# Compressing the second token chunk in four groups, and its keys ahead of all values

### What does this kernel compute?

```python
px = _split_proj(hx @ w_in)          # px[4]: 256 wide, px[5]: 128 wide, px[6]: 32 wide
pc = _split_proj(hc @ w_in)
...
def _mla_q(cq, q_norm_g, w_uq):
    q = _rms_norm(cq, q_norm_g) @ w_uq
...
def _mla_kv(ckv, kv_norm_g, w_ukv):
    kv = _rms_norm(ckv, kv_norm_g) @ w_ukv      # keys 64 and values 64 per head, 8 heads
...
kr_x = _axial_rope(px[6], rope_tables)
...
s = jnp.einsum('bqhd,bkhd->bhqk', qn, kn) + jnp.einsum('bqhd,bkd->bhqk', qr, kr)
p = jax.nn.softmax(s.astype(jnp.float32) * scale, axis=-1).astype(v.dtype)
return jnp.einsum('bhqk,bkhd->bqhd', p, v)
```

### Which lines change?

The compression of chunk 2 is cut into groups and interleaved with the four query products of chunk 1. The order of the up products becomes: keys 0, keys 1, queries, the sums of chunk 2, keys 2, and then all values; before, the values of chunk 0 stood ahead of the queries and those of chunk 1 ahead of keys 2. The context's normalised compression gets a buffer of its own (ckvn_c), so that VectorE no longer waits for the context's values before it writes that of chunk 2. The odd keys of chunk 1 are copied by ScalarE instead of VectorE. ScalarE's value copies of chunks 0 and 1 move behind the keys of chunk 2. "first chunk" means chunk 1.

```diff
--- before.py
+++ after.py
@@ -79,9 +79,9 @@
 
 
 UPS = [("sk", 0, 0), ("sk", 1, 0), ("sq", 1, 0)]
-UPS += [("k", _p, c) for _p in range(2) for c in range(4)] + [("v", 0, kt) for kt in range(2)]
-UPS += [("q", 1, h) for h in range(4)] + [("sk", 2, 0), ("sq", 2, 0)] + [("v", 1, kt) for kt in range(2, 6)]
-UPS += [("k", 2, c) for c in range(4)] + [("v", 2, kt) for kt in range(6, 8)]
+UPS += [("k", _p, c) for _p in range(2) for c in range(4)] + [("q", 1, h) for h in range(4)]
+UPS += [("sk", 2, 0), ("sq", 2, 0)] + [("k", 2, c) for c in range(4)]
+UPS += [("v", 0, kt) for kt in range(2)] + [("v", 1, kt) for kt in range(2, 6)] + [("v", 2, kt) for kt in range(6, 8)]
 UP_AT = {key: r for r, key in enumerate(UPS)}
 SUMS = [(w, ci) for w, ci, _ in UPS if w in ("sk", "sq")]
 
@@ -324,6 +324,7 @@
     wa = [sb("wa%d" % i, (78 + 8 * i) * KB, [128, 8, 256], F32) for i in range(8)]
     fr = [sb("fr%d" % i, at * KB, [128, 1280], F32) for i, at in enumerate((56, 61, 149, 154, 159, 164, 173, 178))]
     wfirst = sb("wfirst", 68 * KB, [128, 4, D], BF16)
+    ckvn_c = sb("ckvn_c", 43 * KB, [128, NCTX], BF16)
     sqk = sb("sqk", 3 * KB, [128, 512], BF16)
     t1 = sb("t1", 4 * KB, [128, 512], F32)
     t2 = sb("t2", 6 * KB, [128, 512], F32)
@@ -387,6 +388,15 @@
     def px_bank(ci, what):
         return bank(4 + what) if ci == 0 else bank((what + 2) % 4)
 
+    def ckvn_of(ci):
+        return ckvn[ci % 2] if ci else ckvn_c
+
+    def keys_done(ci, c):
+
+        if ci == 1:
+            return [(s_kte, 4 + 2 * c + 2)]
+        return [(s_kte, c + 1 if ci == 0 else 13 + c), (s_kto, c + 1 if ci == 0 else 5 + c)]
+
     def up_bank(key):
         return bank((6, 7, 5, 4)[UP_AT[key] % 4])
 
@@ -407,7 +417,7 @@
         if what in ("sk", "sq"):
             return [(s_ln, SUMS.index((what, ci)) + 1)]
         if what == "k":
-            return [(s_kte, 4 * ci + i + 1), (s_kto, 4 * ci + i + 1)]
+            return keys_done(ci, i)
         if what == "v":
             return [(s_vt, i + 1)] if ci < 2 else [(s_vd, i - 5)]
         return [(s_uqe, i + 1)]
@@ -556,11 +566,14 @@
             act.wait_ge(s_ln, i + 1)
             act.activation(out=dst, in_=dst, func=AF.Exp, scale=-0.5).then_inc(s_rs, 1)
 
-        def even_keys(ci):
+        def keys(ci):
             k0, W = KCH[ci][0:2]
             for c in range(4):
                 act.wait_ge(s_ktmm, 4 * ci + c + 1)
                 act.copy(out=kT[0:64, 2 * c, k0:k0 + W], in_=up_bank(("k", ci, c))[0:64, :W]).then_inc(s_kte, 1)
+                if ci == 1:
+                    act.copy(out=kT[64:128, 2 * c + 1, k0:k0 + W],
+                             in_=up_bank(("k", ci, c))[64:128, :W]).then_inc(s_kte, 1)
 
         def values(ci):
             for kt in range(KCH[ci][2], KCH[ci][2] + KCH[ci][3]):
@@ -579,17 +592,17 @@
         rstd("sk", 0, rsc[:], 128.0)
         rstd("sk", 1, rsk[:], 128.0)
         rstd("sq", 1, rsq[:], 256.0)
-        even_keys(0)
-        even_keys(1)
-        values(0)
+        keys(0)
+        keys(1)
         act.wait_ge(*up_mm_count(("sk", 1, 0)))
         square(2, 0, sqk[:], px_bank(2, 0))
         square_queries(2, 0)
         square_queries(2, 1)
         rstd("sk", 2, rsk[:], 128.0)
         rstd("sq", 2, rsq[:], 256.0)
+        keys(2)
+        values(0)
         values(1)
-        even_keys(2)
 
     def tensor_0():
         def mod_product(kc):
@@ -629,14 +642,13 @@
                 if kc == 7:
                     ins.then_inc(s_px, 1)
 
-        def compressed():
-
-            pe.wait_ge(s_ckvn, 2)
-            pe.wait_ge(s_t12, 2)
-            pe.wait_ge(s_cqn, 2)
-            for kc in range(8):
+        def compressed(whats, kcs):
+
+            for kc in kcs:
                 pe.wait_ge(s_hxp, kc + 1)
-                for what in range(4):
+                for what in whats:
+                    if kc == 0:
+                        pe.wait_ge(*((s_ckvn, 2), (s_t12, 2), (s_cqn, 1), (s_cqn, 2))[what])
                     ins = pe.matmul(px_bank(2, what), lhsT=wfirst[:, what, kc * 128:(kc + 1) * 128],
                                     rhs=hxT[:, kc, 512:1024], start=(kc == 0), stop=(kc == 7))
                     if kc == 7:
@@ -676,14 +688,14 @@
             for c in range(4):
                 key = ("k", ci, c)
                 ring_free(key)
-                pe.matmul(up_bank(key)[:, :W], lhsT=wukv_bf[:, c * 128:(c + 1) * 128], rhs=ckvn[ci % 2][:, :W],
+                pe.matmul(up_bank(key)[:, :W], lhsT=wukv_bf[:, c * 128:(c + 1) * 128], rhs=ckvn_of(ci)[:, :W],
                           start=True, stop=True).then_inc(s_ktmm, 1)
 
         def values(ci):
             for t in range(KCH[ci][3] if ci < 2 else 2):
                 key = ("v", ci, KCH[ci][2] + t)
                 ring_free(key)
-                pe.matmul(up_bank(key), lhsT=ckvn[ci % 2][:, t * 128:(t + 1) * 128], rhs=wukv_bf[:, 512:1024],
+                pe.matmul(up_bank(key), lhsT=ckvn_of(ci)[:, t * 128:(t + 1) * 128], rhs=wukv_bf[:, 512:1024],
                           start=True, stop=True).then_inc(s_vmm, 1)
 
         def queries(heads):
@@ -708,14 +720,21 @@
         sum_queries(1)
         keys(0)
         keys(1)
-        values(0)
-        queries(range(2))
-        compressed()
-        queries(range(2, 4))
+        compressed((0, 1), (0, 1))
+        queries((0,))
+        compressed((2, 3), (0, 1))
+        compressed((0, 1, 2, 3), (2, 3))
+        queries((1,))
+        compressed((0, 1, 2, 3), (4, 5))
+        queries((2,))
+        compressed((0, 1), (6, 7))
+        compressed((2, 3), (6, 7))
+        queries((3,))
         sum_keys(2)
         sum_queries(2)
+        keys(2)
+        values(0)
         values(1)
-        keys(2)
         values(2)
 
     def vector_0():
@@ -741,9 +760,7 @@
         def norm_keys(ci):
             W = KCH[ci][1]
             dve.wait_ge(s_rs, SUMS.index(("sk", ci)) + 1)
-            if ci == 2:
-                dve.wait_ge(s_vmm, 2)
-            dve.scalar_tensor_tensor(out=ckvn[ci % 2][:, :W], in0=px_bank(ci, 0)[:, :W], scalar=gkv_sb,
+            dve.scalar_tensor_tensor(out=ckvn_of(ci)[:, :W], in0=px_bank(ci, 0)[:, :W], scalar=gkv_sb,
                                      in1=rsk[:] if ci else rsc[:], op0=ALU.mult, op1=ALU.mult).then_inc(s_ckvn, 1)
 
         def norm_queries(ci):
@@ -786,7 +803,6 @@
         norm_keys(1)
         norm_queries(1)
         odd_keys(0)
-        odd_keys(1)
         queries(range(4))
         rotary_terms(2)
         norm_keys(2)
@@ -877,8 +893,8 @@
             if quad == 0 and p == 0:
                 if kt in (0, 2, 6):
                     ci = (kt + 2) // 4
-                    pe.wait_ge(s_kte, 4 * ci + 4)
-                    pe.wait_ge(s_kto, 4 * ci + 4)
+                    for count in keys_done(ci, 3):
+                        pe.wait_ge(*count)
                     pe.wait_ge(s_krl[ci], 32)
                 elif kt in (10, 14):
                     pe.wait_ge(s_krl[(kt + 2) // 4], 32)
@@ -970,8 +986,9 @@
                 if k == 0:
                     pe.wait_ge(s_ln, len(SUMS))
                     pe.wait_ge(s_uqe, 4)
-                    pe.wait_ge(s_kte, 12)
-                    pe.wait_ge(s_kto, 12)
+                    for count in keys_done(2, 3):
+                        pe.wait_ge(*count)
+                    pe.wait_ge(s_vt, 6)
                     pe.wait_ge(s_vd, 2)
                 if k in FILL_PARTS:
                     fill(k)
```

### Where does the old version spend its time?

The page is one execution under the profiler, slowest core; times in us unless marked ns, Lnnn a source line. Parts: engine busy times, 40 slices in busy tenths (PEclk is TensorE's granted clock), DMA queues, the critical chain, the costliest instruction groups (busy, mean ns, idle before and its releaser), DMA issues.

```text
span 720.9 us, 18127 instructions; the slowest of 8 cores (712.7 to 720.9 us)
## 1 busy us (share of the span) xinstructions
PE 673.8 (93%) x7127; PEld 329.2 (46%) x7127; DVE 355.8 (49%) x475; ACT 412.2 (57%) x489; POOL 157.1 (22%) x125
## 2 busy tenths in 40 slices
PE   2767898999999999999999999999999999999994
PEld 1432354445465645556554444444444444444442
DVE  1225535575562463432622656544535665565568
ACT  2114788899998999999998224433222232232125
POOL 2126511000010010000100243416402233233236
PEclk9767899999999999999999999999999999999998
DMA  8999715000422130000021466733501222121223
GB/s 236 326 323 302 205 40 150 3 3 2 149 62 75 32 90 2 3 3 2 15 78 31 159 212 242 233 119 104 191 28 59 66 81 88 58 88 72 76 89 146
DMA packets 22308, 76.45 MB, mean 106 GB/s; under 512 B 2513, under 2 KB 5073, under 8 KB 21202
## 3 DMA queue, kind: packets, MB, share of 16 engines
q1 hardware_dynamic: 22226, 75.29, 32.8%
HBM read 64.53 MB, written 8.39 MB: 101 GB/s over the span
## 4 chain that ended last, share of the span: by engine, by line
PE 85%; DMA 4%; ACT 4%; issue 3%; DVE 2%; SPq 2%; POOL 0%; DVEq 0%; ACTq 0%; POOLq 0%
PE pb L891 16%; PE pb L1396 15%; PE pb L1153 13%; PE pb L914 12%; PE pb L1429 8%; PE pb L1405 8%; PE pb L960 5%; DMA wa<-w_ada_blk 4%; ACT pt L838 3%; PE pb L953 2%; PE pb L956 2%; SPq L419 1%; PE pb L640 1%; SPq L418 1%; PE pb L679 0%
## 5 line engine op out<-in xcount | busy, mean ns | idle before, releaser
L838 ACT ACTIVATE pt<-pb 128x1024 bf16<-128x1024 f32 x288 | 285.5, 1022 | 21.3 <-PE pb L891 14.0
L891 PE MATMUL pb<-qT,kT 128*32 128x512 bf16 x2304 | 182.5, 383 | 2.7 <-ACT pt L838 1.8
L1396 PE MATMUL pb<-hxT,wgt 128*128 128x512 bf16 x512 | 115.6, 379 | 0.0
L1153 PE MATMUL pb<-hxT,wbf 128*128 128x512 bf16 x448 | 96.9, 379 | 0.0
L914 PE MATMUL pb<-pt,vals 128*32 128x512 bf16 x1152 | 92.9, 381 | 2.4 <-issue 1.8
L891 PEld LDWEIGHTS pb<-qT,kT 128*32 128x32 bf16 x2304 | 64.2, 96 | 66.4 <-issue 44.8
L1357 ACT ACTIVATE sgc<-pb 128x512 f32<-128x512 f32 x32 | 19.1, 597 | 104.7 <-PE pb L1396 99.2
L1396 PEld LDWEIGHTS pb<-hxT,wgt 128*128 128x128 bf16 x512 | 50.0, 98 | 60.5
L321 POOL CAST wbf<-wst 128x1024 bf16<-128x1024 f32 x11 | 12.7, 1174 | 260.4 <-PE pb L960 122.4
L1153 PEld LDWEIGHTS pb<-hxT,wbf 128*128 128x128 bf16 x448 | 43.7, 98 | 53.1 <-issue 0.4
L914 PE MATMUL pb<-pt,ones_bf 128*32 128x512 bf16 x576 | 59.6, 381 | 0.0
(11 more groups left out here) (161 smaller groups left out, 733.9 us busy)
## 6 DMA issues: line engine op xcount, KB each, us to landing
wst<-w_blk SPq DMA_DIRECT2D x36, 512.0 KB, 4.5
wa<-w_ada_blk SPq DMA_DIRECT2D x8, 1024.0 KB, 22.4
out<-rr SPq DMA_DIRECT2D x15, 512.0 KB, 2.6
xq<-x_t SPq DMA_DIRECT2D x12, 512.0 KB, 10.6
wst<-x SPq DMA_DIRECT2D x12, 512.0 KB, 3.6
fr<-front SPq DMA_DIRECT2D x8, 640.0 KB, 23.8
wst<-w_ada_gate SPq DMA_DIRECT2D x8, 512.0 KB, 5.2
wst<-w_o SPq DMA_DIRECT2D x8, 512.0 KB, 4.4
```

What stands on the lines that cost most here:

```text
L838: act.activation(out=pt[i % 4][:], in_=Sps[(i + 1) % 2][:], func=AF.Exp, scale=SM_SCALE).then_inc(s_exp, 1)
L891: ins = pe.matmul(Sps[(i + 1) % 2][m:m + 32, j * 512:(j + 1) * 512], lhsT=kT[:, h0 + j, kt * 128 + m:kt * 128 + m + 32], rhs=qT[:, qc % 2, ...
L1153: ins = pe.matmul(out, lhsT=wbf[k % 5][:, kc * 128:(kc + 1) * 128], rhs=hxT[:, kc, n * 512:(n + 1) * 512], start=(kc == 0), stop=(kc == 7))
L1396: ins = pe.matmul(gbank(m, t), lhsT=wgt[:, 2 * i + t, kc * 128:(kc + 1) * 128], rhs=hxT[:, kc, n * 512:(n + 1) * 512], start=(kc == 0), st ...
```

### How fast was the old version?

| | |
|---|---|
| time, median of 3 | 721.34 us (718.14 to 824.23) |
| profiled execution: its time | 721.92 us |
| its span, slowest core (core 6) | 720.9 us; all cores 712.7 to 720.9 |
| TensorE matmul busy | 673.8 us, 93% |
| ScalarE busy | 412.2 us, 57% |
| VectorE busy | 355.8 us, 49% |
| GpSimd busy | 157.1 us, 22% |
| mean granted TensorE clock, cores 0 to 7 | 0.985, 0.980, 0.981, 0.978, 0.983, 0.984, 0.970, 0.972 |
| chain that ended last, by engine | TensorE 85%, DMA 4%, ScalarE 4%, issue 3%, VectorE 2% |

### Did it help?

New time over old: 1.0041, so close to no change.

The changed kernel takes 722.43 us (median), the kernel before, run beside it, 720.62 us: 1.0041 times as long, 95% interval [1.0028, 1.0054], so 2.9 us (2.0 to 3.9) slower. The profiled execution took 725.15 us; its slowest core is core 2.

The account below looks back on a forecast made before the run. The prediction took a serial chain up to the loop's first scores, not TensorE's capacity, as the bound. Earlier logarithm -0.5, context copies +1.0 and ring waits about +0.3 made +0.8 us; it forecast 722.0 us, range 718.3 to 725.0.

Parts of the forecast that it names:

- a serial chain ahead of the loop: Between 61 and 83 us, before the attention loop: whatever moves the loop's first scores, at 81.24, moves the end by about as much.
- the logarithm of chunk 2 comes 0.5 us earlier: On ScalarE before the loop: its logarithm was put 0.5 us earlier than its 74.73 us.
- two value products no longer stand ahead of the compression: On TensorE before the compression: the context's two value products, some 0.36 us each at half clock, 0.7 to 0.85 together, gained.
- two more copies: In ScalarE's gapless queue before the first scores: the two context values join it, costing 2 x 0.51 = 1.0 us.
- turns of the ring: Four banks before the loop: values behind keys wait for VectorE to clear odd keys, about 0.3 us of waits.
- the fourth value product: On TensorE before the loop: it starts at 81.05 us; three more copies and two ring turns put first scores near 82.2.
- the odd copies by ScalarE cost nothing: ScalarE's odd copies of the first chunk fall into its idle time before 73 us and cost nothing.
- the clock could be the way to a much slower end: At the loop's start: a sparser TensorE before it could prolong half clock by 3 us, giving about 725 us.
- the forecast step: The whole change, ahead of the loop: -0.5 + 1.0 + about 0.3 of ring waits = +0.8 us.

### Why was the prediction right in direction and short in size?

The main cause of the slower time is the new order of keys and values. It makes the loop's first scores start 2.2 us later (27.57 us instead of 25.38 from the sum of squares of chunk 1's keys, mean of the cores), because six value products that stood ahead of the keys of chunk 2, four of them made while TensorE waited for the compression to be normalised, now stand between those keys and the scores. With this order alone put into the kernel before, it took 1.0025 times as long [1.0012, 1.0037]: 1.8 us of the 2.9. The loop gives a part of the later start back, as it now starts at full clock.

Where the other 1.1 us or so lies is not shown. In part it is probably pauses: TensorE stops for up to 2.3 us at fixed places of the loop, about 9 us into it and at several later ones, and resumes 2.2 us or more after a 16 KB packet of instructions began. Summed over the loop they are 1.6 us in the kernel before and 2.0 and 2.3 in two profiles of the changed kernel. With TensorE's stream shifted by 128 waits that do nothing, and all work unchanged, the changed kernel came from 1.0041 (1.0047 in a second measurement) to 1.0014 times the time before, and the kernel before to 0.9990, which leaves 1.7 us between them (0.3 to 3.1). Those waits put off the first product from 9.2 to some 19 us and may cost up to 1 us themselves. But they did not take the pauses away: in the changed kernel they still add up to 2.0 us, at other places. So the gain by the shift is measured, and its cause is open.

Step by step:

- That the change acts on a serial chain ahead of the loop, and that what follows moves with it by about as much: right in the main. The part behind the loop is 327.6 us in both, and with the order alone scores 2.0 us later made 1.8 us of time. But the loop itself changed too, by its clock and its pauses (below); it was 309.0 to 311.0 us in the means of all profiles, and this scatter is as large as the effect.
- That the logarithm of chunk 2 comes 0.5 us earlier: right, 0.44 us (17.89 instead of 18.33 us from sum of squares to sum of squares). But it was not the groups that gave it. With the groups alone the distance stayed at 18.32 us; with the new order alone it was 17.75. What helps is that two value products no longer stand ahead of the compression. The prediction put them at 0.7 to 0.85 us; before, they held the queries up for 1.19 us on every core, more than the gain that was left of it.
- That the values behind the keys cost ScalarE 1.0 us for two more copies and 0.3 us for turns of the ring: the direction right, the term mis-sized. From the sum of squares of chunk 2 to the first scores it took 2.63 us more. The prediction had the fourth value product start 6.8 us after the logarithm's start, and on core 2 it came after 6.9 (82.15 us): so far it held. From there it allowed 1.15 us to the scores, and it took 2.22. In that stretch TensorE waits for no engine. At half clock (0.50 granted) its last four value products start 0.43 us apart, where products at full clock start 0.22 us apart, and the scores follow them; they do not wait for ScalarE's queue, in which the prediction put its 1.0 us. The forecast did not count those products at their own pace, nor that the place in which four of them used to run for nothing stayed empty: TensorE waited there for 2.00 us. With keys 2 put back behind the values the distance fell to 25.91 us.
- That the odd copies by ScalarE cost nothing: 0.2 us in the distance; with VectorE copying them again the time was 1.0026 [0.9997, 1.0056], which leaves their share open.
- That the clock could be the way to a much slower end: it went the other way. The first 10 us of the loop were granted 0.99 to 1.00 in the changed kernel and 0.71 to 0.92 in the kernel before. The low clock came earlier (0.50 from 78.4 to 84.4 on core 2) and ended with the loop's start, where before it reached 1.7 to 2.0 us into the loop on seven cores and 5.8 on one. It fell on products of which most waited for copies anyway, and it paced the last four. TensorE's busy time in the loop fell from 302.9 to 301.8 us. With the order alone the loop was 1.3 us shorter than before, by the clock and by fewer pauses together. The Trainium skill, TensorE: Matmul & The Clock Gate (Part 1: The HAM clock gate), says that a gate sets the clock by how busy the array was of late; the trace agrees, with TensorE busy for only 0.32 us of the 2.0 in which it fell.
- The pauses stood in no term. In the profiles the change adds 0.4 to 0.7 us of them. Whether they also hid the gain of putting the values back is not shown: that kernel, with a start of the loop only 0.5 us later than before, took 1.0051 times as long, and 1.0005 with the shift, while the pauses in its two profiles are 1.7 and 1.3 us.

The predicted 722.0 us lies near the measured 722.43, but the forecast step was 0.7 us (0.8 in its own sum, and 1.0 for the start of the scores) against a measured 2.9. That the figure fits is in part luck: the kernel before, measured again, came out 0.7 us lower.

What stays open: how the time lost to pauses is spread over the timed executions, which have no trace; what else the 128 waits change, as they made the changed kernel 2 us and the one with the values put back 3.3 us faster with at most 0.4 us fewer pauses in the profiles; and what sets the moment at which a packet of instructions is asked for, so also why a place three matmuls earlier meets it late on half of the cores or more, and one matmul earlier (the order alone) on hardly any.

### What carries over to other kernels?

When work is moved behind a step, ask what the engine did with it while it waited: products and copies that ran in the shadow of a wait cost nothing there, and moved behind it they cost their full time, at the clock that the gap they leave brings about. Follow the chain on the engine that issues the step waited for, not on the one that seems busiest. Where differences are below half a per cent and a matmul stream is thousands of instructions long, look for idle time put down to issue at fixed instructions, sum it over the whole stretch and not at one place, and time each variant also with the stream shifted by idle instructions; here that moved the times by 0.7 to 3.3 us, as much as the effect of the edit. Cut the spans at fixed events before trusting a ratio: the distance from the first sum of squares to the first scores told 2.2 us apart with at most 0.25 us of scatter between kernels of the same order, from one profile each.

### What did the runs show of the hardware?

- TensorE stopped for up to 2.3 us at a few matmuls of the stream, the same on all cores of a kernel. The first lies behind number 120, 117, 116, 119, 118 or 115 of the loop as instructions were added or taken away ahead of it, and behind 176 or 177 (180 in the kernel before) with 128 more; the later ones moved with it (717 to 714, 3119 to 3116). TensorE resumed 2.2 to 3.9 us after a 16 KB packet of the instruction queue began, in 115 of 127 pauses within 2.8 us. The Trainium skill, Runtime: NRT & Kernel Launch (Instruction fetch mechanics), says that an engine fetches its instructions in 16 KiB blocks by a queue of its own while it runs the block before, and that crossing a boundary is mostly hidden. The trace agrees on the size: 60 packets moved 0.98 MB. It was not always hidden here: the packet sometimes began less than 2.3 us ahead of the matmul that needed it, both with data transfers filling the DMA engines (76 to 102% in three stretches looked at) and with two packets on them in 2.3 us.
- With 128 idle instructions on TensorE, although they put its first product off by 9.6 us, one kernel was about 3.3 us faster (1.0051 to 1.0005) and another, the kernel before, by 0.7 us, which its interval does not separate from zero.
- In an unbroken row ScalarE's copies of 128x512 from PSUM started 0.48 us apart, though each is shown as 0.6 us long (six in 3.01 us). They took 3.39 us for six when the first ones waited for products paced by VectorE's half-height copies, 0.60 us apart.
- TensorE's products of 128x128 by 128x512 started 0.43 us apart at a granted clock of 0.50 and 0.22 us apart at 1.00.
